# The order of gate and value products around the differential heads, and the distances of those heads

## The diff under test

The distances, negated and with the mask in them, are added to the scores by PE, as a product of the identity with the table, in the same bank. For that the queries are scaled per head as they are evacuated, and the exponential undoes it by its own scale. VectorE takes the maximum, and ScalarE the exponentials, straight from the bank; the units take turns on banks 0 to 3, and all else in that stage uses banks 4 to 7. The first weights are no longer divided by their sum: the second ones are scaled to match, and ScalarE divides as it writes the mixed values.

The order of the products is another: three steps of gate 2 lie among the memory heads and the last behind the turn of their result. Four steps of gate 0 and the four of retention's values lie among the differential heads, after every second turn of the loop. Two steps of the SiLU gate lie behind the norm of these heads and two behind the turn of their result. Gate 1 lies among the retention heads. Buffers are changed to suit.

```diff
@@ -48,7 +48,7 @@
     q = np.arange(P, dtype=np.float64)[:, None]
 
     dist = (P + q) - np.arange(SEQ)[None, :]
-    dist = np.where(dist >= 0, dist, MASKED)
+    dist = np.where(dist >= 0, -dist, -MASKED)
 
     log_g = np.log(1.0 - 2.0 ** (-5.0 - np.arange(RET_HEADS)))
...
@@ -553,12 +553,15 @@
 
     def at(self, what, u):
         return (self.name, what, u)
+
+    def score_banks(self, u):
+        return [self.k.bank()]
 
     def plan(self, s):
         self.scores, self.turns, self.mixes = {}, {}, {}
         for i in range(-3, self.n + 1):
             if i + 3 < self.n:
-                self.scores[i + 3] = [self.k.bank() for _ in range(self.score_banks)]
+                self.scores[i + 3] = self.score_banks(i + 3)
             if 0 <= i + 2 < self.n:
                 self.k.drop(self.scores[i + 2])
...
@@ -691,8 +695,23 @@
     def blocks(self, u):
         return self.units[u][1] + 1
 
+    def slope(self, u):
+        return 2.0 ** -(self.units[u][0] + 1.0)
+
     def soft(self, u):
         return self.m["work"][:, u % 4, :].rearrange("p (c n) -> p c n", c=2)[:, :, 0:self.blocks(u) * P]
+
+    def score_banks(self, u):
+        return [self.k.take_bank(2 * (u % 2) + c) for c in range(2)]
+
+    def plan(self, s):
+        self.k.use_ring(range(4, 8))
+        yield from super().plan(s)
+        self.k.use_ring([0, 1, 2, 3, 4, 5, 6, 7])
+
+    def scored(self, u):
+        first = self.scores[u][0][0]
+        return self.m["banks"][:, first:first + 2, 0:self.blocks(u) * P]
 
     def weights(self, u):
         return self.soft(u)[:, 0, :]
@@ -700,45 +719,36 @@
     def score(self, s, u):
         h, t = self.units[u]
         nk = self.blocks(u) * P
-        s.wait_ge(*self.ready)
+        s.wait_ge(*self.ready, ("ld", "tables"))
         for c in range(2):
-            rows = slice(c * DA_DK, (c + 1) * DA_DK)
-            last = s.e.matmul(self.k.ps(self.scores[u][c][0])[:, 0:nk], self.q[rows, h, t * P:t * P + P],
-                              self.keys[rows, h, 0:nk], start=True, stop=True)
+            rows, out = slice(c * DA_DK, (c + 1) * DA_DK), self.scored(u)[:, c, :]
+            s.e.matmul(out, self.q[rows, h, t * P:t * P + P], self.keys[rows, h, 0:nk], start=True, stop=False)
+            last = s.e.matmul(out, self.m["ident"][:], self.m["dist"][:, SEQ - nk:SEQ], start=False, stop=True)
         return last
 
     def soften_dve(self, s, u):
-        h, _ = self.units[u]
-        st, sm, nk, scale = self.m["st"][:, u % 4, :], self.soft(u), self.blocks(u) * P, DA_DK ** -0.5
-        s.wait_ge(("ld", "tables"), self.at("turned", u - 4), self.free)
-        for c in range(2):
-            s.wait_ge(self.at("scored", u))
-            s.then_inc(s.e.scalar_tensor_tensor(
-                out=sm[:, c, :], in0=self.m["dist"][:, SEQ - nk:SEQ], scalar=-(2.0 ** -(h + 1.0)) / scale,
-                in1=self.k.ps(self.scores[u][c][0])[:, 0:nk], op0=ALU.mult, op1=ALU.add), "dve_out",
-                ("bank", *self.scores[u][c]))
+        st = self.m["st"][:, u % 4, :]
+        s.wait_ge(self.at("scored", u), self.at("written", u - 4))
+        s.then_inc(s.e.tensor_reduce(st[:, 0:2], self.scored(u), AX.X, ALU.max, negate=True), "dve_out")
         s.wait_prev()
-        s.wait_ge(self.at("written", u - 4))
-        s.then_inc(s.e.tensor_reduce(st[:, 0:2], sm, AX.X, ALU.max, negate=True), "dve_out")
-        s.wait_prev()
-        s.then_inc(s.e.tensor_scalar(st[:, 2:4], st[:, 0:2], scale, None, ALU.mult), "dve_out", self.at("bias", u))
+        s.then_inc(s.e.tensor_scalar(st[:, 2:4], st[:, 0:2], self.slope(u), None, ALU.mult), "dve_out", self.at("bias", u))
 
     def soften_act(self, s, u):
         st, sm = self.m["st"][:, u % 4, :], self.soft(u)
-        s.wait_ge(self.at("bias", u))
+        s.wait_ge(self.at("bias", u), self.at("turned", u - 4), self.free)
         for c in range(2):
-            s.then_inc(s.e.activation(sm[:, c, :], sm[:, c, :], ACT.Exp, bias=st[:, 2 + c:3 + c], scale=DA_DK ** -0.5,
-                                      accum_out=st[:, 4 + c:5 + c]), "act_out", self.at("exp", u))
+            s.then_inc(s.e.activation(sm[:, c, :], self.scored(u)[:, c, :], ACT.Exp, bias=st[:, 2 + c:3 + c],
+                                      scale=self.slope(u), accum_out=st[:, 4 + c:5 + c]), "act_out", self.at("exp", u),
+                       ("bank", *self.scores[u][c]))
 
     def weigh(self, s, u):
         st, sm = self.m["st"][:, u % 4, :], self.soft(u)
         s.wait_ge(self.at("exp", u))
-        s.then_inc(s.e.reciprocal(st[:, 6:8], st[:, 4:6]), "dve_out")
+        s.then_inc(s.e.reciprocal(st[:, 6:8], st[:, 4:6]), "dve_out", self.at("scale", u))
         s.wait_prev()
         s.wait_ge("lambda")
-        s.then_inc(s.e.tensor_tensor(st[:, 8:9], st[:, 7:8], self.m["lam"][:, 5:6], ALU.mult), "dve_out")
-        s.wait_prev()
-        s.then_inc(s.e.tensor_scalar(sm[:, 0, :], sm[:, 0, :], st[:, 6:7], None, ALU.mult), "dve_out")
+        s.then_inc(s.e.tensor_scalar(st[:, 8:9], st[:, 7:8], self.m["lam"][:, 5:6], st[:, 4:5], ALU.mult, ALU.mult),
+                   "dve_out")
         s.wait_prev()
         s.then_inc(s.e.scalar_tensor_tensor(out=sm[:, 0, :], in0=sm[:, 1, :], scalar=st[:, 8:9], in1=sm[:, 0, :],
...
@@ -753,10 +763,12 @@
 
     def write_act(self, s, u):
         h, t = self.units[u]
-        out, i = self.k.ps(self.mixes[u][0])[:, 0:DA_DV], t * DA_HEADS + h
-        s.then_inc(s.e.activation(self.y[:, t, h * DA_DV:(h + 1) * DA_DV], out, ACT.Copy), "act_out")
+        st, out, i = self.m["st"][:, u % 4, :], self.k.ps(self.mixes[u][0])[:, 0:DA_DV], t * DA_HEADS + h
+        s.wait_ge(self.at("scale", u))
+        s.then_inc(s.e.activation(self.y[:, t, h * DA_DV:(h + 1) * DA_DV], out, ACT.Copy, scale=st[:, 6:7]), "act_out")
         s.wait_ge(("own", "squared"))
-        s.then_inc(s.e.activation(self.m["junk"][:], out, ACT.Square, accum_out=self.m["unit"][:, i:i + 1]),
+        s.then_inc(s.e.activation(self.m["junk"][:], out, ACT.Square, scale=st[:, 6:7],
+                                  accum_out=self.m["unit"][:, i:i + 1]),
                    "act_out", self.at("written", u), ("bank", *self.mixes[u]), ("own", "squared"))
...
@@ -2639,6 +2651,15 @@
                 s.then_inc(s.e.activation(dst[:, t, c * BANK:(c + 1) * BANK], ps[:], func), "act_out", bank)
             return evacuate
 
+        def to_heads(name, dst, free):
+            def evacuate(s, c, pair, ps, done, bank):
+                s.wait_ge(done, *free)
+                for i in range(2):
+                    h = 4 * c + 2 * pair + i
+                    s.then_inc(s.e.activation(dst[:, h, :], ps[:, i * SEQ:i * SEQ + SEQ], ACT.Copy,
+                                              scale=2.0 ** (h + 1) * DA_DK ** -0.5), "act_out", bank)
+            return evacuate
+
         self.mem_t = Lhs(k, "mem_t", tok("b4"), [("ld", "mem")] * 2, "yt")
         self.v_mem = Rows(k, "v_mem", self.mem_t, columns(w_kv, D, D), act=to_tok("v_mem", tok("b3")))
...
@@ -2651,13 +2672,13 @@
         self.mod0a = Modulation(k, "mod0a", 0, range(4), [spare], [m["decay"][:], m["row_g"][:]], [])
         self.load_decay = LoadDecay(k, "load_decay", [("mod0a", "pe")])
         made_a = [("mod0a", "dve"), ("mod0a", "act")]
-        self.gate2 = Gates(k, "gate2", self.x_t, 2, "b2", [("mem", "pe")], "row_b", [])
+        self.gate2 = Gates(k, "gate2", self.x_t, 2, "mg", [], "row_b", [])
         self.yt2 = Lhs(k, "yt2", tok("b4"), [("mem", "act")] * 2, "yt", [("mem", "pe")])
-        self.br2 = Branch(k, "br2", self.yt2, 2, "b2", "gate2", True, [])
+        self.br2 = Branch(k, "br2", self.yt2, 2, "mg", "gate2", True, [])
         self.lam = Lambda(k, "lam", [("gate2", "dve"), ("turn_rows", "turned", 1)], [("mem", "pe")])
-        self.q_da = Features(k, "q_da", self.x_t, columns(w_in, 0, D), to_feat("q_da", feat("b0"), [("br2", "pe")]))
+        self.q_da = Features(k, "q_da", self.x_t, columns(w_in, 0, D), to_heads("q_da", feat("b0"), [("br2", "pe")]))
         self.k_da = Features(k, "k_da", self.x_t, columns(w_in, D, D), to_feat("k_da", feat("b1"), [("br2", "pe")]))
-        self.v_da = Rows(k, "v_da", self.x_t, columns(w_in, 2 * D, D), act=to_tok("v_da", tok("b2"), [("br2", "dve")]))
+        self.v_da = Rows(k, "v_da", self.x_t, columns(w_in, 2 * D, D), act=to_tok("v_da", tok("b2"), [("mem", "pe")]))
         self.da = DifferentialHeads(k, "da", feat("b0"), feat("b1"), tok("b2"), tok("b3"),
                                     [("q_da", "act"), ("k_da", "act"), ("v_da", "act")],
                                     [("mem", "pe"), ("lam", "sums")])
@@ -2666,11 +2687,11 @@
         self.yt0 = Lhs(k, "yt0", tok("b3"), [("da_norm", 0), ("da_norm", 1)], "yt", [("da", "pe")])
         self.br0 = Branch(k, "br0", self.yt0, 0, "b4", "gate0", False, [("da", "pe")])
         self.qk = Features(k, "qk", self.x_t, columns(w_in, 3 * D, D), to_feat("qk", feat("b0"), [("br0", "pe")]))
```

(46 more changed lines are left out.)

## What the kernel has to compute

```python
def diff_attention(q, k, v, lam_vecs, norm_g, lambda_init):
    ...
    lam = jnp.exp(jnp.sum(lv[0] * lv[1])) - jnp.exp(jnp.sum(lv[2] * lv[3])) + lambda_init
    slopes = 2.0 ** (-8.0 * (jnp.arange(H, dtype=jnp.float32) + 1.0) / H)
    ...
        s = jnp.einsum('bqhcd,bkhcd->bhcqk', q_blk, kf) * scale          # scale = 64 ** -0.5
        s = s - slopes[None, :, None, None, None] * dist[None, None, None]
        s = jnp.where(dist[None, None, None] >= 0, s, -jnp.inf)
        p = jax.nn.softmax(s, axis=-1)
        a = p[:, :, 0] - lam * p[:, :, 1]
        return jnp.einsum('bhqk,bkhe->bqhe', a, vf)
    ...
    o = o * lax.rsqrt(jnp.mean(jnp.square(o), axis=-1, keepdims=True) + EPS) * norm_g
    return (o * (1.0 - lambda_init)).reshape(B, S, H * DA_DV)

# in the block
        proj = x @ w_in[l]
        da_q, da_k, da_v, r_q, r_k, r_v, r_g, m_q, gate_logits = jnp.split(proj, SPLIT_POINTS, axis=-1)
        y_da = diff_attention(...)                                        # 8 heads
        y_ret = retention(...)                                            # 4 heads, 2 chunks of 128
        y_ret = (jax.nn.silu(r_g.astype(jnp.float32)) * y_ret).astype(x.dtype)
        y_mem = memory_attention(...)                                     # 4 heads
        gates = jax.nn.sigmoid(gate_logits + b_gate[l]).reshape(B, S, N_BRANCH, D)
        branch_d = jnp.einsum('bsnc,ncd->bsnd', jnp.stack([y_da, y_ret, y_mem], axis=2), w_branch[l])
        merged = jnp.sum(gates * branch_d, axis=2)
```

## The kernel as it stood

| | |
|---|---|
| median of three runs | 2199.09 us (2193.99 to 2202.98) |
| the profiled execution's own time | 2200.74 us |
| span of the profile | 2199.0 us |
| mean granted PE clock | 0.952 |
| PE busy | 2020.0 us (92%) |
| VectorE (DVE) busy | 1556.1 us (71%) |
| ScalarE (ACT) busy | 998.0 us (45%) |
| PE's share of the chain that ended last | 77% |

### One profiled run, no edit

One profiled execution on the slowest core, in us unless ns is written; L12 is line 12 of the kernel. 1 busy time (PEld: TensorE's weight loads), 2 busy tenths in 40 slices (PEclk: granted clock), 3 DMA queues, 4 the chain that ended last, 5 costly groups with the idle time before them and its releaser, 6 DMA issues.

```text
span 2199.0 us, 24740 instructions
## 1 busy us (share of the span) xinstructions
PE 2020.0 (92%) x9742; PEld 1676.9 (76%) x9742; DVE 1556.1 (71%) x1938; ACT 998.0 (45%) x1164; POOL 199.3 (9%) x264
## 2 busy tenths in 40 slices
PE   6999889998998999989979998688999899988996
PEld 6989679787877778768868886567888688777885
DVE  4577664668666787759867778887877787766444
ACT  4444454454444666533344344564433444344442
POOL 1000000000000000001001110260111121000000
PEclk9999889999999999989989999799999899989999
DMA  7566335546644898858648874105987598525550
GB/s 283 189 209 226 130 111 190 183 145 220 217 161 162 307 330 313 314 197 260 198 162 287 276 241 145 56 20 177 321 289 248 188 324 296 195 97 172 190 185 28
DMA packets 252052, 453.03 MB, mean 206 GB/s; under 512 B 11873, under 2 KB 141153, under 8 KB 251937
## 3 DMA queue, kind: packets, MB, share of 16 engines
q1 hardware_dynamic: 224848, 359.17, 48.6%
q0 software_dynamic: 26400, 90.12, 12.3%
q10 hardware_dynamic: 688, 2.16, 0.3%
HBM read 450.35 MB, written 1.05 MB: 205 GB/s over the span
## 4 chain that ended last, share of the span: by engine, by line
PE 77%; DVE 12%; ACT 5%; DMA 2%; issue 2%; POOL 1%; ACTq 0%; DVEq 0%; SPq 0%
PE bank L2109 30%; PE bank L2136 15%; PE bank L462 13%; PE bank L521 5%; PE bank L1740 3%; DVE lo L255 3%; PE bank L1763 3%; ACT hi L246 2%; DMA raw<-in_w 2%; PE bank L1991 1%; PE bank L2120 1%; POOL work L916 1%; PE bank L329 1%; DVE bn L1159 1%; PE bank L1642 1%
## 5 line engine op out<-in xcount | busy, mean ns | idle before, releaser
L255 DVE TENSOR_TENSOR lo<-raw,hi 128x2048 fp32r<-128x2048 f32 x342 | 779.6, 2287 | 331.2 <-ACT hi L246 329.8
L246 ACT ACTIVATE hi<-raw 128x2048 fp32r<-128x2048 f32 x342 | 650.9, 1910 | 338.4 <-PE bank L2136 169.1
L2109 PE MATMUL bank<-hi,xt_hi 128*128 128x512 f32 x1008 | 403.9, 401 | 9.7 <-DVE xt_lo L388 9.7
L2109 PE MATMUL bank<-hi,xt_lo 128*128 128x512 f32 x1008 | 397.1, 394 | 0.0
L2109 PE MATMUL bank<-lo,xt_hi 128*128 128x512 f32 x1008 | 396.2, 393 | 0.0
L2109 PEld LDWEIGHTS bank<-hi,xt_hi 128*128 128x128 f32 x1008 | 192.1, 191 | 49.7 <-issue 11.4
L2109 PEld LDWEIGHTS bank<-hi,xt_lo 128*128 128x128 f32 x1008 | 191.5, 190 | 41.7
L2109 PEld LDWEIGHTS bank<-lo,xt_hi 128*128 128x128 f32 x1008 | 192.1, 191 | 38.8 <-issue 0.2
L2136 PE MATMUL bank<-hi,ht_hi 128*128 128x512 f32 x504 | 166.4, 404 | 6.0 <-DVE ht_lo L2195 6.0
L2136 PE MATMUL bank<-hi,ht_lo 128*128 128x512 f32 x504 | 162.2, 396 | 0.0
L2136 PE MATMUL bank<-lo,ht_hi 128*128 128x512 f32 x504 | 161.6, 394 | 0.0
(11 more groups left out here) (386 smaller groups left out, 3249.5 us busy)
## 6 DMA issues: line engine op xcount, KB each, us to landing
raw<-in_ffn_wi SPq DMA_DIRECT2D x220, 512.0 KB, 5.0
raw<-in_w SPq DMA_DIRECT2D x80, 1024.0 KB, 5.9
raw<-in_ffn_wo SPq DMA_DIRECT2D x55, 1024.0 KB, 5.0
raw<-in_w_in SPq DMA_DIRECT2D x40, 1024.0 KB, 5.2
spare<-in_mod_w POOLq DMA_DIRECT2D x76, 512.0 KB, 5.7
b<-in_mod_w POOLq DMA_DIRECT2D x68, 512.0 KB, 5.4
raw<-in_w SPq DMA_DIRECT2D x32, 512.0 KB, 4.8
raw<-in_w_branch SPq DMA_DIRECT2D x12, 1024.0 KB, 5.1
```

Source lines behind the costliest of these rows:

```text
L246: s.then_inc(s.e.activation(self.m["hi"][:, n % SPLIT_SLOTS, 0:used], self.m["raw"][:, n % RAW_SLOTS, 0:used], ACT.Copy), "act_hi", ("hi", n))
L255: s.then_inc(s.e.tensor_tensor(self.m["lo"][:, n % SPLIT_SLOTS, 0:used], self.m["raw"][:, n % RAW_SLOTS, 0:used], self.m["hi"][:, n % SPLI ...
L2109: last = s.e.matmul(ps[:], a[:, kk, tok], b[:, j, :], start=(kk == 0 and p == 0), stop=(kk == KD - 1 and p == 2))
```

## Expected

The prediction took the order of work on PE to bound the kernel; its terms, -9 -2 -2 +11 +1, came near -1 to -2 us, giving 2197 us, range 2186 to 2210.

## On the chip

The kernel now needs 0.52% more time.

The changed kernel takes 2209.41 us (median of 12 runs, 2202.18 to 2217.31) where the kernel before took 2196.45 us beside it. The ratio is 1.0052, with a 95% interval of 1.0039 to 1.0065: slower by 0.5%. The range held the time; the forecast of no change did not hold.

The account below looks back on a forecast made before the run.

Parts of the forecast that it names:

- the forecast of no change: Whole kernel: about the same time, 2197 us likeliest; chance of same 0.66, faster 0.16, slower 0.18.
- terms that add up to 1 or 2 us less: Whole kernel: -9 heads, -2 hand-over to branch 0, -2 memory's hand-over, +11 retention's norm, +1 feature hand-over.
- The added products: Differential heads: distance products on PE, full-width and priced like the scores, add about 10.4 us in all.
- The estimate of 8 us for the stage's fill, drain and stalls: Differential heads: 8 us added for fill, drain and stalls where an evacuation waits for its step's end, making 80 us.
- the predicted 72 us of steps, units and distance products: Differential heads on PE: 16 units 17.6 us, eight steps 43.6 us, distance products about 10.4 us.
- Stalls of VectorE and ScalarE: Woven differential heads: in-order engines stall every pair 1.5 us more than allowed, giving 2210 us; slower had chance 0.18.
- The loss behind retention: Retention's norm loses its covering steps: PE stands about 17 us where it had 5.8, about 11 us back.
- The small terms: Hand-overs: branch 0 about 2 us less, memory some 2 us less, features 1 us more.
- The hand-over to branch 0: Before branch 0's first product: loses its 2.3 us of waiting, counted as -2 in the sum.
- The feature products end in a hand-over: Feature products: their hand-over adds 1 us.
- memory's hand-over: Behind the memory heads: a hand-over of the same kind as branch 0's, should give some 2 us.

## Looking back

### Why the prediction was wrong

**The outcome.** The kernel became 13 us slower (2209.4 us, ratio 1.0052, interval 1.0039 to 1.0065), where no change was forecast, with 2197 us as the likeliest time and terms that add up to 1 or 2 us less. Two losses, each undone alone on the chip, make it so; the first, some 13 us, was not foreseen and is the cause of the miss. First, the distance products were laid between the query products, so that weights of 64 rows and of 128 rows alternate on PE; with only the order within a unit changed, query products first, the kernel took 2194.6 us instead of 2209.4. Second, retention's norm lost the product steps that ran beside it, as forecast; with those put back alone it took 2198.9 us. With both it took 2188.7 us, 0.5% below the kernel before.

**The added products were mis-sized: this is the step that failed.** The prediction put the distance products at 10.4 us in all, by the time of the score products before, and the heads with eight product steps at 80 us, a gain of 9 over the 89 us that the same work took. Measured were 92.5 us, a loss of 3.5. The distance products' own time was priced well: with all products of 128 rows they took 0.22 us for 128 columns and 0.43 for 256, which is 1.30 us for a pair of units (the short and the long block of a head) and 10.4 us in all. What they and the query products do to each other was put at nothing, without a reason. In the kernel before, the two query products of a unit lie in different halves of the rows and overlap: both of a long unit took 0.70 us together, less than twice 0.43. With the identity of 128 rows between them, each product, of queries and of distances alike, takes 0.41 us for 128 columns and 0.63 for 256. That is 0.2 us more than where all have 128 rows and no height changes. So a pair of units needs 4.18 us for its scores instead of about 1.2 (0.49 + 0.70); over eight pairs that is some 24 us, 13 more than the estimate. The Trainium skill says this ("TensorEngine Tiling (Array Packing)", Key Properties): a change of tiling mode, other than of the tile within a mode, drains TensorE. This trace agrees that each change costs, 0.2 us for each product of two instructions. Whether the time goes to that drain or to the weight load is not shown: where heights alternate, the load starts with its product (291.13 and 291.14 us), and with one height 0.1 us before it (282.66 and 282.77).

**The estimate of 8 us for the stage's fill, drain and stalls was about right.** Take the predicted 72 us of steps, units and distance products, add the missing 13, and 92.5 us leaves about 7. Some 3 of these are a stretch at a granted clock of 0.50 near the stage's start, which the estimate did not name. The run with one row height took 80.5 us for the stage and the run with the query products first 80, both without such a stretch; that is the predicted 80. Stalls of VectorE and ScalarE, named as the way to a slower kernel of 2210 us, were not the cause: PE was busy 89.6 of the 92.5 us, and with the distances back on VectorE the stage took 83.4 us. So the range, up to 2210 us, held the 2209.4 us by luck: its upper end stood for another cause.

**The loss behind retention was right.** Forecast were about 17 us from the last retention product to the next branch, of which 5.8 were idle before, so 11 us back. Measured: 17.1 us. With the cover put back alone, the mixer's end (the turn of the merged branches, behind which the order of the work is unchanged) came 9.7 us earlier, and the kernel took 10.6 us less.

**The small terms came out right, one of them by luck.** The hand-over to branch 0 gave 1.7 us (2.3 forecast). The feature products end in a hand-over that costs 1 us more, as forecast. The heads began 1.9 us earlier, where 2 were forecast from memory's hand-over, but the size came right by luck: at the start of the value products in front of the heads the changed kernel was only 0.3 us ahead (206.97 against 207.27 us), or 1.1 us counted from the start of the memory heads. The rest came at a higher granted clock from 223 to 236 us, 0.87 against 0.74. Together: -1.9 + 3.5 - 1.7 + 11.3 + 1.0 = 12.2 us, which is the shift of the mixer's end in the two traces (458.0 to 470.2 us).

**The two halves of the change by themselves.** The new order alone, with the distances on VectorE, is no gain: 2198.5 us, ratio 1.0005 (0.999 to 1.0021), since the uncovered norm takes back what the weaving gives. The distances on PE, with 64 and 128 rows in turn, are a loss in the old order of the steps too: 2210.3 us, ratio 1.0059 (1.0029 to 1.009). That was not expected, as VectorE had set the pace there with 5.3 us for a pair of units. With them PE sets it: at a granted clock of 1.00 a pair takes 5.2 us, but part of the stage runs at 0.50, where it takes 9.4. Why the clock falls there is not known, and the distances in the old order with the query products first were not run.

### What to carry to other kernels

A matmul's price depends on its neighbours: where products of 64 rows and of 128 rows alternate, price each at what it takes behind a change of height, and lay those of one height together. A product that relieves another engine is paid by PE, so ask first who sets the pace once it is there. And when independent steps are moved to fill one wait, look at the wait that they covered where they were.

### What the runs showed of the hardware

- A product of two float32 instructions took 0.22 us for 128 columns and 0.43 for 256 among products of the same row height, and 0.41 and 0.63 where heights alternate, at a granted clock of 1.0.
- With the two query products of a unit side by side, on the two halves of the rows, both together took 0.42 and 0.63 us: as much as one alone took with a product of 128 rows on either side.
- With the distances on PE in the old order, the profile shows PE busy through a stretch of 19.4 us, and it was granted 0.50 (1.2 GHz) all the while. Before it, PE had run weight products at a mean of 0.71 (228 to 235.8 us), waited 0.7 us, and run 2.8 us of score products at 0.99. It was granted a mean of 0.93 in the 6 us behind the stretch, a step of weight products, and 1.00 in the 7 us after that. With the distances in the new order, the mean over the heads' stage was 0.96.
